# Encoder trunk on 8 cores: the input in two transfers, the rotary keys from unsplit operands, the squares on ScalarE

## The chip, the cores and the metric

The kernel runs on the 8 cores of one Trainium2 chip, without any traffic between the cores. Each core computes 64 of the 512 output tokens and everything those tokens need. The metric is the device time of the slowest core, in microseconds. The kernel before took 495.29 us, the median of two runs (495.13 and 495.45).

Each core has four computing engines with instruction streams of their own. TensorE (PE in the rows) multiplies matrices into PSUM, VectorE (DVE) does elementwise work and reductions, ScalarE (ACT) does scaled copies and functions, GpSimd (POOL) does elementwise work in SBUF. SyncE (SP) issues nearly all DMAs. They meet at semaphores only.

## The reference

A trunk of two pre-norm residual layers on 512 tokens of width 1024, in float32. The change lies in the very first stage of the first layer. What is computed there, cut to what matters:

```python
h = rmsnorm(x, ev_norm)                    # x * rsqrt(mean(x*x) + eps) * gain
z = h @ w_in
c_q, c_kv, k_pe, qkv_b = split(z)          # 256, 128, 32 and 1536 columns
q_a  = rmsnorm(c_q, q_norm) @ w_q_up       # compressed queries of mixer A
kv   = rmsnorm(c_kv, kv_norm) @ w_kv_up    # compressed keys and values of mixer A
k_pe = apply_rope(k_pe, cos_a, sin_a)      # the rotary key, shared by all heads of mixer A
# attention of mixers A and B, output projection, SwiGLU; then a layer with
# neighbourhood attention and a second SwiGLU; a final rmsnorm
```

The factor rsqrt(mean(x*x) + eps) belongs to a token, and every product with w_in is linear. So the kernel multiplies x times gain by w_in at once and applies the factor to the results.

## The kernel before, in words

**Layout.** Activations lie transposed: 128 of the 1024 channels on the partitions (8 such k tiles), tokens along the free axis. `x_all` holds the whole input of a core, 128 x 8 x 512, 2 MB. A core orders the tokens so that its own and its window (184, `W`) come first.

**Order of the work.** `SLOTS` is a list of weight chunks written out by hand; all engines walk through it in the same order, each doing in slot s its own share of the chunks around s. TensorE uses the chunk of slot s in `use`. The first slots are ckv 0, ckv 1 (compressed keys and values, 4 k tiles each), kpe 0 (rotary keys, all 8 k tiles, 64 columns: the 32 and the same 32 with halves swapped), cq 0 to 3 (compressed queries), vB 0 to 7 (values of mixer B, with vA 0 after vB 5), then the chunks A and B with the attention between them.

**Split products.** Where 512 tokens are multiplied, both operands are split into a high and a low float32r part, and `product` (L501 to L503) makes three one-pass matmuls in place of a float32 one. ScalarE writes the high parts (L866), VectorE the low ones (L1139 for weights, L1331 for the input); `split` is called in slots found by `_split_slot`, and TensorE waits for `w_lo_ready` and `xn_lo_done`. cq uses plain float32 operands: the raw chunk and `xq`, the input of the 184 tokens times gain, which GpSimd makes (L1508).

**The input's norm.** ScalarE squares four of the k tiles (L1006) and VectorE the other four (L1336). GpSimd adds them in four pairs (L1513), VectorE adds the rest (L1342). `first_norm` (L524), behind cq 1 on TensorE, sums over the partitions. ScalarE takes the root (L882), VectorE the reciprocal (L1148), `rms`. GpSimd then multiplies three rotary tables by `rms`: tK (L1517), tBk (L1519), tBq (L1521). VectorE goes on with the splits of the next vB chunks, then scales the compressed keys, `c_kv` (L1385), and queries, `c_q` (L1387). ScalarE squares c_kv (L1045). At the head of slot vB 2 TensorE turns `rms` into a column (L833) and sums those squares (L837); the queries' squares follow at the head of vB 3 (L841). The chain goes on through ScalarE's root, VectorE's reciprocal and `cn_kv`, GpSimd's low part (L1480), and is wanted by slot vA.

**Queues.** SyncE issues in order: gain, ckv 0, x tiles 0 and 1 as one DMA each, ckv 1, x tiles 2-3 and 4-5, kpe, x tiles 6-7, then the four cq chunks, the tables and the vB chunks. Weights land in eight raw places used in turn. SyncE waits for a place: for `w_lo_ready` where its last chunk was split, and for `chunk_used` where it was not, so everything behind such a wait is late with it.

Of the kernel before, what the change touches and what calls it, by code (L numbers as in the profile page):

```python
# [63 lines left out]
def _slots():  # L64
    s = [("ckv", 0), ("ckv", 1), ("kpe", 0)] + [("cq", i) for i in range(4)] + [("vB", k) for k in range(6)]
# [27 lines left out]
def split_cols(c):  # L93

    phase, i = CHUNKS[c]
    if phase == "A":
        return 4 * P, 5 * P
    if phase in ("ckv", "kpe", "vB", "vA", "u0", "d0") or (phase == "B" and i % 4 < 2) or (phase == "c" and i % 3 != 1):
        return 0, width(c)
    return None  # L100
# [90 lines left out]
for _c in SPLIT[3:]:  # L191
    SPLIT_AT.setdefault(_split_slot(_c), []).append(_c)
# [5 lines left out]
X_PARTS = [(0, 1), (1, 2), (2, 4), (4, 6), (6, 8)]  # L198
# [9 lines left out]
def build(nc, xT, gains, consts, tabK, tabA, tabB, tabBq, lnc, cmask, bias, fin_rows, streams, out):  # L208
    ctx = ExitStack()
    with ctx:  # L210
# [104 lines left out]
        with late:  # L315
# [32 lines left out]
        w_lo_ready, xn_lo_done, sq_dve, sq_summed, rms_done, rcol_done, c_done, cn_kv_done, cn_q_done, kpe_done, kpe_step, vB_dve, \  # L348
# [3 lines left out]
                "w_lo_ready xn_lo_done sq_dve sq_summed rms_done rcol_done c_done cn_kv_done cn_q_done kpe_done kpe_step vB_dve "  # L352
# [4 lines left out]
        xo_done, tab_done, sq_added, xq_done, cn_lo_done, ropeB_mul, norm_done, acc_done, srms_done, hid_done, bt_done, \  # L357
            zero_done = [sem(n) for n in (
                "xo_done tab_done sq_added xq_done cn_lo_done ropeB_mul norm_done acc_done srms_done hid_done bt_done "
# [87 lines left out]
        def _(sp):  # L447
# [25 lines left out]
            sp.dma_start(gain[:], gains).then_inc(gain_landed, 16)  # L473
            for n, (a, b) in enumerate(X_PARTS):
                if n in (0, 2, 4):
                    load(n // 2)
                sp.dma_start(x_all[:, a:b, :], xT[:, a:b, :]).then_inc(x_landed[n], 16)
            for c in range(3, len(CHUNKS)):
# [17 lines left out]
        def _(pe):  # L496
# [23 lines left out]
            def first_norm():  # L520

                pe.wait_ge(cst_landed, 16)
                pe.wait_ge(sq_summed, 3)
# [142 lines left out]

            def use(phase, i):

                c = CHUNK[phase, i]
                if split_cols(c):  # L670
# [3 lines left out]
                if phase == "ckv":  # L674
                    for j in range(4):
# [3 lines left out]
                elif phase == "kpe":  # L679
                    for k in range(KT):  # L680
                        last = product(ps[0:2 * ROPE, 1, :], tile(c, k, 2 * ROPE), xn(k, 0, S), k == 0, k == KT - 1)
                elif phase == "cq":
                    pe.wait_ge(xq_done, i + 1)
# [180 lines left out]
        def _(act):  # L864
# [134 lines left out]
            for k in range(KT):  # L999
# [3 lines left out]
                if k in (3, 7):  # L1003
                    split(k // 4 + 1)
            for k in range(0, KT, 2):
# [127 lines left out]
        def _(dve):  # L1133
# [194 lines left out]
            for k in range(KT):  # L1328
# [4 lines left out]
                if k in (3, 7):  # L1333
                    split(k // 4 + 1)
            for k in range(1, KT, 2):
                tt(sq[:, k, :], x_all[:, k, :], x_all[:, k, :], mul).then_inc(sq_dve, 1)  # L1336
            for n, (a, b) in enumerate(((0, 2), (4, 6), (0, 4))):
                if n < 2:
                    dve.wait_ge(sq_added, 2 * n + 2)
                else:  # L1340
                    dve.wait_ge(sq_summed, 2)
                tt(sq[:, a, :], sq[:, a, :], sq[:, b, :], add).then_inc(sq_summed, 1)  # L1342
            for s in range(NS):
# [44 lines left out]
                if past(s) == ("vB", 1):  # L1388
                    dve.wait_ge(tab_done, 1)
                    tt(kpe[NOPE:QA, 0, :], ps[0:ROPE, 1, :], tK[0:ROPE, :], mul)  # L1390
                    tt(kpe[NOPE:QA, 1, :], ps[ROPE:2 * ROPE, 1, :], tK[ROPE:2 * ROPE, :], mul).then_inc(kpe_step, 1)
# [84 lines left out]
        def _(pool):  # L1476
# [26 lines left out]
            pool.wait_ge(gain_landed, 16)  # L1503
            for j in range(4):
# [5 lines left out]
            for j in range(4):  # L1510
                pool.wait_ge(sq_act, j + 1)
                pool.wait_ge(sq_dve, j + 1)
                tt(sq[:, 2 * j, :], sq[:, 2 * j, :], sq[:, 2 * j + 1, :], add).then_inc(sq_added, 1)  # L1513

# [196 lines left out]
```

## Time and profile before

| | before |
|---|---|
| median of 2 runs | 495.29 us |
| the profiled execution's own time | 494.01 us |
| its span, slowest core (core 3) | 492.2 us |
| spans of the eight cores | 487.5 to 492.2 us |
| mean granted TensorE clock, eight cores | 0.951 to 0.961 of full |
| busy in the span: TensorE, VectorE, ScalarE, GpSimd | 92%, 55%, 45%, 23% |
| chain that ended last, largest shares | TensorE 61%, VectorE 12%, issue 11%, ScalarE 6% |
| moved by DMA | 106.61 MB, mean 217 GB/s |

The profiled execution took 1.28 us less than the median. Its span runs from the first instruction to the last on the slowest core, and 1.8 us lie outside it. Times in the rows are microseconds from the start of the span of the core named. A busy share says how long an engine had an instruction in it, not whether that mattered for the end; a matmul's end is modelled, so the pace of TensorE is read from one start to the next.

### The profile page before, as it was taken

What the parts mean: (1) busy time and instruction counts of PE and PEld (TensorE: products, weight loads), DVE (VectorE), ACT (ScalarE), POOL (GpSimd) and SP (SyncE); (2) the same over time, 40 slices, a digit from 0 to 9 for tenths busy, and PEclk for the clock granted to TensorE, in tenths of its full rate; (3) what the DMA queues carried; (4) which work ended last, traced back from release to release, by engine and by line L of the source; (5) the groups of instructions that cost most, each with busy time, mean ns of one, the idle gap of its engine ahead of it and who ended that gap; (6) DMA issues with size and microseconds to landing.
All of it is one profiled execution on the core that took longest, in us unless ns stands there. A gap on an engine that the chain in (4) does not pass through costs nothing.

```text
span 492.2 us, 7339 instructions; the slowest of 8 cores (487.5 to 492.2 us)
## 1 busy us (share of the span) xinstructions
PE 454.1 (92%) x2750; PEld 357.7 (73%) x2750; DVE 268.7 (55%) x424; ACT 222.3 (45%) x401; POOL 111.2 (23%) x95
## 2 busy tenths in 40 slices
PE   2898999999989979999999996999989999999994
PEld 1586876767768869999998896999979993333531
DVE  1978356466552285578867883666566652201100
ACT  3613555466463265466456553545555632300201
POOL 2541103232543022224554531011100000000000
PEclk9988999899999988899999997999999999989899
DMA  8973222120153689999766777877699998999970
GB/s 202 342 219 91 71 86 70 44 65 1 44 171 111 232 237 318 331 338 327 253 211 214 215 213 213 269 230 237 190 280 339 337 314 239 338 341 342 315 255 21
DMA packets 33602, 106.61 MB, mean 217 GB/s; under 512 B 3936, under 2 KB 5728, under 8 KB 33568
## 3 DMA queue, kind: packets, MB, share of 16 engines
q1 hardware_dynamic: 32832, 104.85, 67.2%
q10 hardware_dynamic: 736, 1.31, 0.8%
q8 instruction: 22, 0.36, 0.3%
q14 instruction: 12, 0.10, 0.1%
HBM read 105.88 MB, written 0.26 MB: 216 GB/s over the span
## 4 chain that ended last, share of the span: by engine, by line
PE 61%; DVE 12%; issue 11%; ACT 6%; POOL 5%; DMA 2%; SPq 1%; ACTq 1%; DVEq 0%; POOLq 0%
PE ps L664 13%; PE ps L508 12%; PE ps L509 5%; DVE w_lo L1139 4%; POOL hid L1559 4%; PE ps L501 3%; PE ps L503 3%; PE ps L502 3%; PE ps L733 3%; ACT w_hi L866 2%; DMA x_all<-in_xT 2%; PE ps L570 2%; PE ps L562 2%; PE ps L589 2%; PE ps L770 2%
## 5 line engine op out<-in xcount | busy, mean ns | idle before, releaser
L508 PE MATMUL ps<-xb,w_hi 128*128 128x368 f32 x240 | 74.9, 378 | 6.2 <-DVE xb L1243 3.1
L508 PE MATMUL ps<-xb,wf_hi 128*128 128x368 f32 x240 | 70.5, 365 | 0.5 <-DVE xb L1243 0.5
L509 PE MATMUL ps<-xb,w_lo 128*128 128x184 f32 x240 | 61.0, 254 | 0.0
L509 PE MATMUL ps<-xb,wf_lo 128*128 128x184 f32 x240 | 59.7, 249 | 0.0
L508 PEld LDWEIGHTS ps<-xb,w_hi 128*128 128x128 f32 x240 | 47.2, 196 | 10.5 <-DVE w_lo L1139 6.2
L1139 DVE TENSOR_TENSOR w_lo<-w_raw,w_hi 128x512 fp32r<-128x512 f32 (+2 forms) x37 | 37.1, 1009 | 22.0 <-ACT w_hi L866 21.9
L509 PEld LDWEIGHTS ps<-xb,w_lo 128*128 128x128 f32 x240 | 48.1, 200 | 0.0
L509 PEld LDWEIGHTS ps<-xb,wf_lo 128*128 128x128 f32 x240 | 46.7, 195 | 0.0
L508 PEld LDWEIGHTS ps<-xb,wf_hi 128*128 128x128 f32 x240 | 45.9, 191 | 0.7 <-DVE xb L1243 0.7
L1139 DVE TENSOR_TENSOR w_lo<-w_early,w_hi 128x1024 fp32r<-128x1024 f32 x21 | 25.6, 1223 | 20.2 <-ACT w_hi L866 20.2
L1139 DVE TENSOR_TENSOR wf_lo<-w_early,wf_hi 128x1024 fp32r<-128x1024 f32 x22 | 32.2, 1471 | 7.8 <-ACT wf_hi L866 7.8
L1484 POOL TENSOR_TENSOR p<-p,small 128x512 f32<-128x512 f32 x24 | 25.7, 1077 | 45.4 <-DVE small L1164 45.4
L866 ACT ACTIVATE w_hi<-w_raw 128x512 fp32r<-128x512 f32 (+2 forms) x37 | 27.0, 738 | 13.3 <-PE ps L503 5.3
L501 PE MATMUL ps<-xn_hi,w_hi 128*128 128x512 f32 (+1 forms) x48 | 22.0, 459 | 10.9 <-DVE xn_lo L1331 10.7
L1554 POOL TENSOR_TENSOR gated<-gated,rms_b 128x368 f32<-128x368 f32 x11 | 19.2, 1749 | 56.4 <-ACT gated L937 56.4
L508 PE MATMUL ps<-h,wf_hi 128*128 128x368 f32 x80 | 25.9, 390 | 4.1 <-DVE h L1139 3.9
L508 PE MATMUL ps<-h,w_hi 128*128 128x368 f32 x96 | 27.8, 360 | 0.6 <-DVE w_lo L1139 0.3
L866 ACT ACTIVATE wf_hi<-w_early 128x1024 fp32r<-128x1024 f32 x22 | 22.9, 1048 | 6.3 <-PE ps L509 6.3
L509 PE MATMUL ps<-h,w_lo 128*128 128x184 f32 x96 | 23.7, 247 | 0.0
L1559 POOL TENSOR_TENSOR hid<-hid,gated 128x368 f32<-128x368 f32 x11 | 21.0, 1912 | 11.4 <-DVE hid L1261 11.4
L733 PEld LDWEIGHTS ps<-o,w_raw 128*128 128x128 f32 x128 | 20.1, 190 | 3.9 <-issue 3.9
L733 PE MATMUL ps<-o,w_raw 128*128 128x184 f32 x128 | 21.4, 320 | 1.3 <-issue 0.7
(267 smaller groups left out, 1043.1 us busy)
## 6 DMA issues: line engine op xcount, KB each, us to landing
w_early<-in_w_u SPq DMA_DIRECT2D x36, 512.0 KB, 13.6
w_early<-in_w_d SPq DMA_DIRECT2D x24, 512.0 KB, 11.6
w_raw<-in_w_u SPq DMA_DIRECT2D x19, 512.0 KB, 6.5
w_early<-in_w_c SPq DMA_DIRECT2D x12, 512.0 KB, 6.5
w_raw<-in_w_d SPq DMA_DIRECT2D x11, 512.0 KB, 5.4
w_late<-in_w_u SPq DMA_DIRECT2D x10, 512.0 KB, 17.3
w_raw<-in_w_B SPq DMA_DIRECT2D x16, 256.0 KB, 2.7
w_raw<-in_w_eo SPq DMA_DIRECT2D x8, 512.0 KB, 4.9
```

Source lines behind the costliest of these rows:

```text
L501: mm(dst, lhs[0], rhs[0], start=first, stop=False, **kw)
L502: mm(dst, lhs[0], rhs[1], start=False, stop=False, **kw)
L503: return mm(dst, lhs[1], rhs[0], start=False, stop=final, **kw)
L508: mm(halves(dst[:, 0:2 * n], n), lhs[0], pair, start=first, stop=False, skip_group_check=True)
L509: return mm(dst[:, 0:n], lhs[1], pair[:, 0, :], start=False, stop=final, skip_group_check=True)
L664: mm(ps[0:NQ, bank, 0:n], lhs, w[:, 0:n], start=first, stop=final)
L733: last = mm(ps[:, m // 2, (m % 2) * W:(m % 2 + 1) * W], raw_tile(c, j), o[:, k, :], start=(k == 0 and m % 2 == 0), stop=(k == 7), skip_gro ...
L866: return nc.scalar.activation(out, in_, ACT.Copy, scale=scale)
L1139: return tt(out, full, high.bitcast(F32), sub)
L1484: tt(pu, pu, rden[:, t:t + 1].to_broadcast([P, n]), mul).then_inc(norm_done, 1)
L1554: tt(gated[:], gated[:], twice(rms_b[:]), mul).then_inc(srms_done, 1)
L1559: tt(hid[:], hid[:], gated[:], mul).then_inc(hid_done, 1)
```

## The change

It touches the first 60 us or so and nothing behind.

- The input comes in two DMAs of four k tiles (1 MB each), with the chunks kpe and ckv 0 ahead of both and ckv 1 behind them. Slots 1 and 2 change places: ckv 0, kpe 0, ckv 1.
- kpe is not split any more. GpSimd multiplies the raw chunk by the input's gain in place, ahead of the four `xq`. `rotary_keys` multiplies it by the raw input in plain float32. The first 256 tokens go to PSUM partitions 0 to 63 and the last 256 to partitions 64 to 127, as two matmuls of 256 columns, each 64 weight columns wide. The first four k tiles run ahead of ckv 0 and the last four in slot kpe, before ckv 1.
- VectorE reads the rotary keys from these two halves: four multiplications of 256 tokens and one addition instead of two of 512 and the addition.
- ScalarE makes all eight squares, VectorE adds them up one after the other. GpSimd's additions are gone.
- GpSimd multiplies tBk and tBq by `rms` behind the memset of qB in slot vB 5's share, no longer directly after tK.

```diff
-    s = [("ckv", 0), ("ckv", 1), ("kpe", 0)] + [("cq", i) for i in range(4)] + [("vB", k) for k in range(6)]
+    s = [("ckv", 0), ("kpe", 0), ("ckv", 1)] + [("cq", i) for i in range(4)] + [("vB", k) for k in range(6)]
...
-    if phase in ("ckv", "kpe", "vB", "vA", "u0", "d0") or ...
+    if phase in ("ckv", "vB", "vA", "u0", "d0") or ...
...
-X_PARTS = [(0, 1), (1, 2), (2, 4), (4, 6), (6, 8)]
+X_PARTS = [(0, 4), (4, 8)]
...                                                                          # SyncE
+            load(CHUNK["kpe", 0])
+            load(CHUNK["ckv", 0])
             for n, (a, b) in enumerate(X_PARTS):
-                if n in (0, 2, 4):
-                    load(n // 2)
                 sp.dma_start(x_all[:, a:b, :], xT[:, a:b, :]).then_inc(x_landed[n], 16)
-            for c in range(3, len(CHUNKS)):
+            for c in range(2, len(CHUNKS)):
...                                                                          # TensorE
-                pe.wait_ge(sq_summed, 3)
+                pe.wait_ge(sq_summed, KT - 1)
...
+            def rotary_keys(half):
+                c = CHUNK["kpe", 0]
+                pe.wait_ge(x_landed[half], 16)
+                pe.wait_ge(xq_done, 1)
+                for k in range(4 * half, 4 * half + 4):
+                    w = raw(c)[:, k * 2 * ROPE:(k + 1) * 2 * ROPE]
+                    for n in range(2):
+                        last = mm(ps[n * 2 * ROPE:(n + 1) * 2 * ROPE, 1, 0:S // 2], w, x_all[:, k, n * S // 2:(n + 1) * S // 2],
+                                  start=(k == 0), stop=(k == KT - 1))
+                return last
...
                 if phase == "ckv":
+                    if i == 0:
+                        rotary_keys(0)
+                    pe.wait_ge(w_lo_ready, SPLIT_NO[c] + 1)
...
                 elif phase == "kpe":
-                    for k in range(KT):
-                        last = product(ps[0:2 * ROPE, 1, :], tile(c, k, 2 * ROPE), xn(k, 0, S), k == 0, k == KT - 1)
+                    last = rotary_keys(1)
                 elif phase == "cq":
-                    pe.wait_ge(xq_done, i + 1)
+                    pe.wait_ge(xq_done, i + 2)
...                                                                          # ScalarE
-                if k in (3, 7):
-                    split(k // 4 + 1)
-            for k in range(0, KT, 2):
+                if k == 5:
+                    split(CHUNK["ckv", 1])
+            for k in range(KT):
                 nc.scalar.activation(sq[:, k, :], x_all[:, k, :], ACT.Square).then_inc(sq_act, 1)
...                                                                          # VectorE
-            for k in range(1, KT, 2):
-                tt(sq[:, k, :], x_all[:, k, :], x_all[:, k, :], mul).then_inc(sq_dve, 1)
-            for n, (a, b) in enumerate(((0, 2), (4, 6), (0, 4))):
...
-                tt(sq[:, a, :], sq[:, a, :], sq[:, b, :], add).then_inc(sq_summed, 1)
+            for k in range(1, KT):
+                dve.wait_ge(sq_act, k + 1)
+                if k > 1:
+                    dve.wait_ge(sq_summed, k - 1)
+                tt(sq[:, 0, :], sq[:, 0, :], sq[:, k, :], add).then_inc(sq_summed, 1)
...
-                    tt(kpe[NOPE:QA, 0, :], ps[0:ROPE, 1, :], tK[0:ROPE, :], mul)
-                    tt(kpe[NOPE:QA, 1, :], ps[ROPE:2 * ROPE, 1, :], tK[ROPE:2 * ROPE, :], mul).then_inc(kpe_step, 1)
+                    for n in range(2):
+                        ts, a = slice(n * S // 2, (n + 1) * S // 2), n * 2 * ROPE
+                        tt(kpe[NOPE:QA, 0, ts], ps[a:a + ROPE, 1, 0:S // 2], tK[0:ROPE, ts], mul)
+                        last = tt(kpe[NOPE:QA, 1, ts], ps[a + ROPE:a + 2 * ROPE, 1, 0:S // 2], tK[ROPE:2 * ROPE, ts], mul)
+                    last.then_inc(kpe_step, 1)
...                                                                          # GpSimd
+            pool.wait_ge(landed[raw_place(CHUNK["kpe", 0])[0]], LANDINGS[CHUNK["kpe", 0]])
+            w, g = raw(CHUNK["kpe", 0]).rearrange("p (k n) -> p k n", k=KT), gain[:, GAIN["ev"]:GAIN["ev"] + KT]
+            tt(w, w, g.unsqueeze(2).to_broadcast([P, KT, 2 * ROPE]), mul).then_inc(xq_done, 1)
...
-            for j in range(4):
-                pool.wait_ge(sq_act, j + 1)
-                pool.wait_ge(sq_dve, j + 1)
-                tt(sq[:, 2 * j, :], sq[:, 2 * j, :], sq[:, 2 * j + 1, :], add).then_inc(sq_added, 1)
...
-            tt(tBk[:], tBk[:], twice(rms[:]), mul).then_inc(tab_done, 1)
-            tt(tBq[:], tBq[:], twice(rms[:, 0:W]), mul).then_inc(tab_done, 1)
...
                     nc.gpsimd.memset(qB[:], 0.0).then_inc(zero_done, 1)      # behind past(s) == ("vB", 5)
+                    tt(tBk[:], tBk[:], twice(rms[:]), mul).then_inc(tab_done, 1)
+                    tt(tBq[:], tBq[:], twice(rms[:, 0:W]), mul).then_inc(tab_done, 1)
```

## Rows read from the trace of the kernel before

**Rows 1.** The chain that ended last, first 45 us: start, length, what.

```profile
5.34 10.22 DMA x_all<-in_xT
...
32.93 5.94 DVE w_lo L1139 x3
...
40.19 2.08 PE ps L837 x2
```

**Rows 2.** Timeline of GpSimd: start, length, instruction, idle before it.

```profile
11.43 0.80 POOL L1508 TENSOR_TENSOR xq<-x_all,gain 128x368 f32<-128x368 f32 x1 [1.09 <-DMA x_all<-in_xT]
13.22 0.93 POOL L1508 TENSOR_TENSOR xq<-x_all,gain 128x368 f32<-128x368 f32 x1 [0.99 <-DMA x_all<-in_xT]
15.69 0.99 POOL L1508 TENSOR_TENSOR xq<-x_all,gain 128x368 f32<-128x368 f32 x1 [1.54 <-DMA x_all<-in_xT]
...
33.08 1.53 POOL L1517 TENSOR_TENSOR tK<-tK,rms 64x512 f32<-64x512 f32 x1 [7.16 <-DVE rms L1148]
34.58 2.37 POOL L1519 TENSOR_TENSOR tBk<-tBk,rms 128x1024 f32<-128x1024 f32 x1
36.91 1.41 POOL L1521 TENSOR_TENSOR tBq<-tBq,rms 128x368 f32<-128x368 f32 x1
```

**Rows 3.** Timeline of TensorE, matmuls alone, 9 to 46 us.

```profile
9.46 0.76 PE L501 MATMUL ps<-xn_hi,w_hi 128*128 128x512 f32 x1 [9.46 <-DVE xn_lo L1331]
...
10.03 0.63 PE L502 MATMUL ps<-xn_lo,w_hi 128*128 128x512 f32 x1
...
10.45 0.63 PE L503 MATMUL ps<-xn_hi,w_lo 128*128 128x512 f32 x1
...
18.55 0.40 PE L503 MATMUL ps<-xn_hi,w_lo 128*128 128x512 f32 x1
...
24.53 3.19 PE L686 MATMUL ps<-xq,w_raw 128*128 128x184 f32 x16
27.55 1.27 PE L524 MATMUL ps<-sq,cst 128*128 128x512 f32 x2
...
31.52 0.59 PE L501 MATMUL ps<-w_hi,xn_hi 128*128 128x512 f32 x1
...
37.97 0.95 PE L833 MATMUL ps<-cst,rms 128*128 128x1 f32 x8
...
45.54 0.79 PE L841 MATMUL ps<-sq,cst 128*128 128x184 f32 x4
```

**Rows 4.** Timeline of TensorE at 458 us: two 64-column tiles, 256 columns each.

```profile
458.44 0.43 PE L664 MATMUL ps<-w_last,xP 128*64 128x256 f32 x1
458.45 0.44 PE L665 MATMUL ps<-w_last,xP 128*64 128x256 f32 x1
458.70 0.44 PE L664 MATMUL ps<-w_last,xP 128*64 128x256 f32 x1
```

**Rows 5.** Timeline of VectorE, 16 to 39 us.

```profile
16.34 1.55 DVE L1331 SCALAR_TENSOR_TENSOR xn_lo<-x_all,gain,xn_hi 128x512 fp32r<-128x512 f32 x2 [0.32 <-ACT xn_hi L866]
...
25.95 1.42 DVE L1342 TENSOR_TENSOR sq<-sq 128x512 f32<-128x512 f32 x2 [1.16 <-POOL sq L1513]
...
38.79 0.68 DVE L1385 TENSOR_TENSOR c_kv<-ps,rms 128x512 f32<-128x512 f32 x1
```

**Rows 6.** VectorE's three splits of 30 to 40 us: shortest, middle, longest, ns.

```profile
L1139 DVE TENSOR_TENSOR w_lo<-w_raw,w_hi x3: 628/1455/4100, 32.8 to 37.4; 128x512 fp32r<-128x512 f32 x3
```

**Rows 7.** Timeline of ScalarE, 15 to 20 us.

```profile
17.34 2.18 ACT L1006 ACTIVATE sq<-x_all 128x512 f32<-128x512 f32 x4
```

**Rows 8.** Stretches of core 3; the third figure from the end is the granted clock.

```profile
23.00:38.00 15.00, 15.00 (x66) 12.65 (x65) 12.20 (x9) 3.72 (x6) 7.84 (x5) 0.81 0.76 220
...
40.00:43.00 3.00, 2.81 (x5) 1.59 (x6) 1.87 (x3) 2.26 (x5) 0.00 (x0) 0.52 0.40 118
...
54.00:77.00 23.00, 23.00 (x105) 17.76 (x104) 9.57 (x19) 11.33 (x22) 2.08 (x2) 1.00 0.21 63
```

**Rows 9.** Stretch of core 5, with the same columns.

```profile
34.00:38.00 4.00, 4.00 (x23) 3.36 (x21) 4.00 (x2) 0.00 (x0) 4.00 (x3) 1.00 0.58 150
```

More of the change, by code:

```diff
@@ L97, in split_cols @@
         return 4 * P, 5 * P
-    if phase in ("ckv", "kpe", "vB", "vA", "u0", "d0") or (phase == "B" and i % 4 < 2) or (phase == "c" and i % 3 != 1):
+    if phase in ("ckv", "vB", "vA", "u0", "d0") or (phase == "B" and i % 4 < 2) or (phase == "c" and i % 3 != 1):
         return 0, width(c)
@@ L190 @@
 SPLIT_AT = {}
-for _c in SPLIT[3:]:
+for _c in SPLIT[2:]:
     SPLIT_AT.setdefault(_split_slot(_c), []).append(_c)
@@ L346, in build @@
                 "own_silu_done").split()]
-        w_lo_ready, xn_lo_done, sq_dve, sq_summed, rms_done, rcol_done, c_done, cn_kv_done, cn_q_done, kpe_done, kpe_step, vB_dve, \
+        w_lo_ready, xn_lo_done, sq_summed, rms_done, rcol_done, c_done, cn_kv_done, cn_q_done, kpe_done, kpe_step, vB_dve, \
             qA_step, qA_done, ropeB_done, kB_done, qB_done, min_done, rden_done, pt_dve, o_dve, res_high, res_done, xb_low, gate_sum, gate_done, up_done, \
@@ L351, in build @@
             own_hid_done, hP_done, own_summed, y_gained, fin_dve = [sem(n) for n in (
-                "w_lo_ready xn_lo_done sq_dve sq_summed rms_done rcol_done c_done cn_kv_done cn_q_done kpe_done kpe_step vB_dve "
+                "w_lo_ready xn_lo_done sq_summed rms_done rcol_done c_done cn_kv_done cn_q_done kpe_done kpe_step vB_dve "
                 "qA_step qA_done ropeB_done kB_done qB_done min_done rden_done pt_dve o_dve res_high res_done xb_low gate_sum gate_done up_done "
@@ L355, in build @@
                 "own_hid_done hP_done own_summed y_gained fin_dve").split()]
-        xo_done, tab_done, sq_added, xq_done, cn_lo_done, ropeB_mul, norm_done, acc_done, srms_done, hid_done, bt_done, \
+        xo_done, tab_done, xq_done, cn_lo_done, ropeB_mul, norm_done, acc_done, srms_done, hid_done, bt_done, \
             zero_done = [sem(n) for n in (
-                "xo_done tab_done sq_added xq_done cn_lo_done ropeB_mul norm_done acc_done srms_done hid_done bt_done "
+                "xo_done tab_done xq_done cn_lo_done ropeB_mul norm_done acc_done srms_done hid_done bt_done "
                 "zero_done").split()]
@@ L665, in own_product @@
                 return mm(ps[NQ:P, bank, 0:n], lhs, w[:, n:2 * n], start=first, stop=final)
+            def rotary_keys(half):
[8 more added lines that the diff above has]
+                return last
             def use(phase, i):
                 c = CHUNK[phase, i]
-                if split_cols(c):
+                if split_cols(c) and phase != "ckv":
                     pe.wait_ge(w_lo_ready, SPLIT_NO[c] + 1)
@@ L1332, in _ @@
                     op0=mul, op1=sub).then_inc(xn_lo_done, 1)
-                if k in (3, 7):
-                    split(k // 4 + 1)
-            for k in range(1, KT, 2):
-                tt(sq[:, k, :], x_all[:, k, :], x_all[:, k, :], mul).then_inc(sq_dve, 1)
-            for n, (a, b) in enumerate(((0, 2), (4, 6), (0, 4))):
[L1338 to L1341, printed above, removed]
-                tt(sq[:, a, :], sq[:, a, :], sq[:, b, :], add).then_inc(sq_summed, 1)
+                if k == 5:
+                    split(CHUNK["ckv", 1])
+            for k in range(1, KT):
[3 more added lines that the diff above has]
+                tt(sq[:, 0, :], sq[:, 0, :], sq[:, k, :], add).then_inc(sq_summed, 1)
             for s in range(NS):
```

## The prediction, made blind

> **What bounds the kernel now.** I read the page first: TensorE is busy 92% of the span, so the few places matter where it waits or runs slowly. The change ends before 60 us, so next came the chain of waits over the first 45 us, then each engine's timeline, then the granted clock by stretches. The chain has three things to look at [rows 1]. It begins with the input's DMAs, up to about 15.6 us. Behind the reciprocal of `rms` it runs through three weight splits on VectorE, 5.94 us, and from there over c_kv and its squares to L837 on TensorE at 40.19. TensorE starts at 9.46 and has work without a gap from there to 27.55, though its first matmuls are slow; it stands still once more, from the end of L833 at 38.92 to L837 [rows 1, 3]. Behind that pause its clock falls to the lower level, 1.2 GHz: granted 0.52 from 40 to 43 us [rows 8]. The three splits are one short, one middle and one very long one of 4.10 us [rows 6]. The long one starts as GpSimd's tK, tBk and tBq run back to back from 33.08 to 38.32 [rows 2], and ends half a microsecond behind tBk. So VectorE was held by GpSimd.
>
> **Arrival of the input.** The first new x DMA is complete after the same bytes as the third old x part (gain, two weight chunks, four k tiles): I take its arrival, 11.4 us [rows 2]. The old fourth part came at 13.2 with 0.5 MB more, the fifth at 15.7 with another 0.75 MB (kpe and two tiles) [rows 2]. The second new half stands 1 MB behind the first: 13.2 + 2.45 x 0.5/0.75 = 14.85. ckv 1 is 0.25 MB behind, at 15.7, and its high part can follow the sixth tile's without a pause. SyncE has four DMA issues fewer ahead of cq; nothing waits for them.
>
> **TensorE up to first_norm.** It used to start at 9.46; now it starts on the raw input at 11.4, since kpe's weights, the first chunk, are long there and GpSimd's one multiplication of them (128 x 512; tK of 64 x 512 took 1.53, rows 2; between 1 and 3 us) is done before 9. Two 64-column matmuls of 256 columns start 0.01 us apart and the next pair 0.26 behind [rows 4]: they run side by side. A k tile has two such passes. The clock starts low: 0.42 from one 512-column pass to the next at 10 us [rows 3], against 5.98/25 = 0.24 between 18.55 and 24.53 [rows 3]; I give the new passes the same prices, as the 0.26 of rows 4 is close to 0.24. The first half of the keys: 8 x 0.42 = 3.4, to 14.8. ckv 0: 12 x 0.24 = 2.9, to 17.7. Second half of the keys: 8 x 0.25 = 2.0, to 19.7. ckv 1: 2.9, to 22.6. cq 0 and 1: 27.55 - 24.53 = 3.0, to 25.6. Three changes between 64- and 128-column tiles: the old kpe chunk had two with an unbroken pace [rows 3], so nothing at the low end; at the high end a matmul's length less the pace, 0.40 - 0.24 = 0.16 each. I take 0.1 each. first_norm starts at **25.9** instead of 27.55, **1.65 us earlier**.
> The Trainium skill has a rule against this arrangement: changing the tiling mode drains TensorE ("TensorEngine Tiling (Array Packing)", Key Properties). By it the high end holds, and first_norm would be 0.2 us later.
>
> **The sum of squares.** The old fifth x part gave its two low parts 17.89 - 15.69 = 2.2 us after arrival [rows 2, 5]. Now four and a split follow each arrival, some 2.1 us more: to 19.1. ckv 1 wants its last tile at about 22, so it is covered by 2 us. ScalarE's squares, 0.54 each [rows 7], run from about 18.3 to 22.6; VectorE's seven additions, 0.71 each where GpSimd stands still [rows 5], from 19.4 to 24.4. first_norm at 25.9 covers this by 1.5 us; were it gone, each further microsecond of the second half's arrival would cost one.
>
> **Behind first_norm.** Root and reciprocal move by 1.65. Of the splits, the first stays 0.63; the second is held by tK alone (1.53 instead of 1.53 + 2.37) and takes 4.10 - 2.37 = 1.7; the third is free, 0.7. That is 3.1 instead of 5.94, **2.9 saved** [rows 1, 2, 6]. c_kv starts at 38.79 - 1.65 - 2.9 = 34.2 [rows 5], and L837 could start 1.4 later, as it did (38.79 to 40.19), at 35.6. TensorE gets there at: 25.9 + 3.97 (27.55 to 31.52) + 6.45 (31.52 to 37.97) = 36.3 for L833 [rows 3]. So the pause is gone and TensorE is the later by 0.7 us and the length of L833. From L833 to L841 it took 7.57 us [rows 3]; without pause and without the low clock it is L833 at about 0.6, L837 as long as L524's 1.1 (27.55 to ScalarE's root, an estimate from the 1.27 of its row less its tail), and 12 x 0.24: 4.6. L841 starts at 40.9 instead of 45.54: **4.65 us earlier**.
>
> **What moves at no price.** tBk and tBq, 3.8 us on GpSimd, come in slot vB 5's share. Their reader is the first key product of chunk B 1, over 15 us behind; splits of VectorE held meanwhile (at most 3.8 us) are made two or more slots ahead. VectorE's rotary keys take two instructions more; between nothing and 2 x 0.68, on a queue whose next product is wanted at vA, and c_kv comes 4.6 earlier there too. vB 2's load now waits for the use of kpe on SyncE, with vB 3, tM and x behind it: at 19.7 instead of about 14; its product is wanted after 36. From 54 to 77 us TensorE was busy all the time at granted 1.00 [rows 8], so nothing there gives more, and what follows hangs on TensorE or on places that it frees: I pass the 4.65 on whole. The profiled execution would take 494.0 - 4.7 = 489.3. It was 1.3 us under the median, so against the median of the runs: 495.3 - 4.7 = **490.6 us**. Its own range, with the arrival off by 1 us, the tile changes and about 1 us lost or won behind: 489.0 to 492.5.
>
> **Rivals.**
> *Earlier input.* From 11.4 to 15.7 came 1.25 MB, 0.29 MB/us [rows 2]. If fewer DMAs hold this rate from the start, 1.7 MB need 5.9 us, with some 2.7 us for issue and first bytes 8.6: 2.8 us earlier, all through. Gain 7.4, **487.9 us**. Against it: nothing in the issue order held the old first tiles back either, and they came late. The Trainium skill speaks for it: DMAs of 1 MiB and more are the ones that near full rate ("DMA: Bandwidth & Descriptors", Bandwidth). Chance 0.12.
> *Input in one piece.* Both halves share the engines and arrive together at 14.85. TensorE starts 3.4 later and has everything then. Gain 1.25, **494.0 us**. For it: the old parts overlapped with the cq chunks issued behind them. Chance 0.10.
> *The clock takes it back.* The granted clock was 0.81 from 23 to 38 us [rows 8], up to about where the pause begins. Without the pause 0.81 might go on to 77: a pass took 6.45/24 = 0.27 there and 0.24 before, 12% more, on 39 us 4.8. No gain, **495.4 us**. Against it: core 5 ran at granted 1.00 from 34 to 38 us with TensorE busy all 4 us before any pause [rows 9]. By the Trainium skill this rival would be the rule: 13/16 of the clock holds while three cores of a die run dense matmuls ("TensorE: Matmul & The Clock Gate", Part 1). The 23 us at 1.00 of rows 8 speak against it. Chance 0.12.
> *The tiles go one after the other.* In slots ckv 0 and kpe both tiles read the same 64 weight columns and one input tile, unlike in rows 4. If that makes them serial, the keys cost 3.4 + 2.0 more, 5.4 in all. This alone passes the gain: **496.0 us**, slower. It decides from a pair pace of about 0.48 us. Chance 0.03.
> *The change doesn't do what it says:* only half of the keys come first, the rest behind ckv 0; a start at the first half's arrival needs no more, so this has no price. 0.03 are left for what I haven't seen.
>
> **How the numbers follow.** Forecast 0.60, with 490.6. The range 487.0 to 494.5 takes in the forecast's own range, the earlier and the late input (0.82) and leaves out the clock, the serial tiles and the rest. 2% is 9.9 us, about what a measurement of this kernel can tell from no change. Only an earlier input with luck behind it gets there: faster 0.03. Slower by so much: 0.02. Within: 0.95.
>
> **What would show it.** Right: first matmul near 11.4, L524 near 25.9, the three splits within about 3.1 us, no idle time ahead of L837, L841 near 40.9, and the B stage earlier by the same. Wrong: a first x half far from 11.4; L524 released by VectorE's last addition; granted 0.81 far beyond 40; pairs of L664's kind not starting together; or a new pause in the attention, after which less than 4 us are left.

## The result, and the profile after

The changed kernel takes **489.49 us**, the median of 11 runs (487.92 to 495.47), beside 494.96 for the kernel before on the same chip (10 runs, 492.88 to 496.35). The ratio is **0.9891, 95% interval 0.9869 to 0.9912**: 4.3 to 6.5 us less. The profiled execution took 487.99 us with a span of 486.0 on core 3; the span before was 492.2. The forecast was 490.6 in a range of 487.0 to 494.5.

A program on eight cores falls in some executions into a second level, here some 10 us higher, and on two of the three chips of the experiments most executions lay there; so medians are compared with medians of the same chip, and traces with traces of cores that it did not touch.

The chain that ended last in the changed kernel (start, length, what):

```profile
2.12 8.29 DMA x_all<-in_xT
...
10.46 3.68 PE ps L675 x16
...
17.66 1.88 PE ps L675 x16
```

It leaves the input once and stays on TensorE up to 72 us; the links through VectorE's splits and ScalarE's squares [rows 1] are gone. In this view a piece starts where the one before it ends; the timeline has the starts. TensorE's timeline, matmuls alone:

```profile
10.46 3.68 PE L675 MATMUL ps<-x_all,w_raw 128*64 128x256 f32 x16 [10.46 <-DMA x_all<-in_xT]
14.07 0.80 PE L501 MATMUL ps<-xn_hi,w_hi 128*128 128x512 f32 x1
...
17.03 0.39 PE L502 MATMUL ps<-xn_lo,w_hi 128*128 128x512 f32 x1
17.26 0.40 PE L503 MATMUL ps<-xn_hi,w_lo 128*128 128x512 f32 x1
17.59 1.95 PE L675 MATMUL ps<-x_all,w_raw 128*64 128x256 f32 x16
19.47 0.50 PE L501 MATMUL ps<-xn_hi,w_hi 128*128 128x512 f32 x1
19.80 0.43 PE L502 MATMUL ps<-xn_lo,w_hi 128*128 128x512 f32 x1
20.06 0.43 PE L503 MATMUL ps<-xn_hi,w_lo 128*128 128x512 f32 x1
...
22.68 3.19 PE L700 MATMUL ps<-xq,w_raw 128*128 128x184 f32 x16
25.70 1.22 PE L524 MATMUL ps<-sq,cst 128*128 128x512 f32 x2
...
35.95 0.94 PE L847 MATMUL ps<-cst,rms 128*128 128x1 f32 x8
36.76 1.10 PE L851 MATMUL ps<-sq,cst 128*128 128x512 f32 x2
...
40.50 0.78 PE L855 MATMUL ps<-sq,cst 128*128 128x184 f32 x4
```

L847, L851 and L855 are the old L833, L837 and L841. A row with no bracket did not wait: L851 follows L847 at once, where the old L837 stood behind a pause [rows 1, 3]. L855 starts at 40.50 against 45.54 [rows 3], 5.04 us earlier. Over the eight cores this lead is 4.3 to 8.7 us with a median of 5.3, and the spans are shorter by 4.2 to 7.7 us with a median of 5.35: what is gained in front reaches the end.

Where the tile shape changes, the pace shows it: from 17.26 to 17.59 it is 0.33 us, with 0.23 ahead of it, and from 19.47 to 19.80 again 0.33, with 0.26 behind it.

VectorE and GpSimd around it, and the three splits behind `rms` alone (shortest, middle, longest, ns):

```profile
18.97 5.46 DVE L1353 TENSOR_TENSOR sq<-sq 128x512 f32<-128x512 f32 x7
...
27.68 3.35 DVE L1162 RECIPROCAL rms<-rms 128x512 f32<-128x512 f32 x1 [2.65 <-ACT rms L896]
30.95 2.91 DVE L1153 TENSOR_TENSOR w_lo<-w_raw,w_hi 128x512 fp32r<-128x512 f32 x3
33.78 0.68 DVE L1396 TENSOR_TENSOR c_kv<-ps,rms 128x512 f32<-128x512 f32 x1
```

```profile
L1153 DVE TENSOR_TENSOR w_lo<-w_raw,w_hi x3: 627/680/1761, 31.0 to 33.2; 128x512 fp32r<-128x512 f32 x3
```

```profile
10.55 1.56 POOL L1525 TENSOR_TENSOR xq<-x_all,gain 128x368 f32<-128x368 f32 x2 [4.31 <-DMA x_all<-in_xT]
13.90 2.00 POOL L1525 TENSOR_TENSOR xq<-x_all,gain 128x368 f32<-128x368 f32 x2 [1.80 <-DMA x_all<-in_xT]
31.18 1.53 POOL L1529 TENSOR_TENSOR tK<-tK,rms 64x512 f32<-64x512 f32 x1 [15.27 <-DVE rms L1162]
...
48.09 2.89 POOL L1550 TENSOR_TENSOR tBk<-tBk,rms 128x1024 f32<-128x1024 f32 x1
50.95 1.02 POOL L1551 TENSOR_TENSOR tBq<-tBq,rms 128x368 f32<-128x368 f32 x1
```

The longest split fell from 4.10 us [rows 6] to 1.76: only tK still holds it. The third fell from 1.46 to 0.68, since tBq held it too. The Trainium skill ("SBUF — State Buffer", SBUF: two separate sides) calls the port pair that VectorE and GpSimd share an exclusive lock, held for a whole instruction. The lengths agree with it: the long split began at 33.39 before and 31.50 after, and each ended about 0.55 us behind the GpSimd instruction that held it (tBk at 36.95, tK at 32.71).

**Where the rest of the span's 6.2 us is.** The chain now leaves TensorE for the first time at 72.33 us. The same place lies at 77.37 in the kernel before, so the lead is 5.04 still. Behind it come matmuls of cn_q (before, then after), and the five microseconds from there:

```profile
87.01 1.92 PE L708 MATMUL ps<-cn_q,w_raw 128*128 128x184 f32 x8 [1.86 <-ACT sw L866]
```

```profile
81.97 1.49 PE L722 MATMUL ps<-cn_q,w_raw 128*128 128x184 f32 x8 [1.85 <-ACT sw L880]
```

```profile
87.00:92.00 5.00, 4.99 (x27) 3.83 (x27) 3.58 (x8) 1.94 (x5) 2.59 (x3) 0.66 0.08 20
```

```profile
82.00:87.00 5.00, 5.00 (x34) 3.77 (x35) 3.48 (x8) 2.72 (x7) 2.55 (x3) 1.00 0.34 101
```

The same wait, 1.86 and 1.85 us, was followed by a granted clock (third figure from the end) of 0.66 before and 1.00 after. The first L570 of the next chunk stands at 92.17 against 85.55: 6.62 us. The lead was 8.0 us at 358 us and 6.2 at the end: at 411 us the changed kernel had a granted 0.79 over 8 us, where the kernel before had 1.00 in the same stage (419 to 427). Waits and orders are the same in both places. So 5.04 us are the change's and the rest of this one pair of traces is the clock's.

### The profile page after: what moved, and what is told of

Same layout as the page of the kernel before. It is cut to its first block, busy times and chain, and to the rows that moved or that the text cites. A ratio compares the mean times of both kernels' runs of the same rounds, so it can differ in the third digit from the quotient of the medians.

```text
span 486.0 us, 7358 instructions; the slowest of 8 cores (482.7 to 486.0 us)
## 1 busy us (share of the span) xinstructions
PE 451.0 (93%) x2758; PEld 357.5 (74%) x2758; DVE 263.6 (54%) x425; ACT 223.6 (46%) x404; POOL 105.7 (22%) x92
## 4 chain that ended last, share of the span: by engine, by line
PE 63%; issue 12%; DVE 10%; POOL 6%; ACT 6%; DMA 2%; ACTq 0%; SPq 0%; DVEq 0%; POOLq 0%
PE ps L664 14%; PE ps L508 11%; PE ps L509 5%; POOL hid L1571 4%; PE ps L501 4%; PE ps L502 4%; PE ps L503 4%; DVE w_lo L1153 3%; PE ps L747 3%; ACT w_hi L880 2%; PE ps L570 2%; PE ps L562 2%; PE ps L589 2%; DMA x_all<-in_xT 2%; PE ps L784 2%
## 5 line engine op out<-in xcount | busy, mean ns | idle before, releaser
L508 PE MATMUL ps<-xb,wf_hi 128*128 128x368 f32 x240 | 71.9, 370 | 0.5 <-DVE xb L1257 0.5
L509 PEld LDWEIGHTS ps<-xb,wf_lo 128*128 128x128 f32 x240 | 47.8, 199 | 0.0
L1153 DVE TENSOR_TENSOR w_lo<-w_raw,w_hi 128x512 fp32r<-128x512 f32 (+2 forms) x36 | 33.4, 933 | 23.4 <-ACT w_hi L880 23.3
L880 ACT ACTIVATE w_hi<-w_early 128x1024 fp32r<-128x1024 f32 x21 | 21.8, 1046 | 1.0 <-PE ps L509 1.0
```

Source lines behind the costliest of these rows:

```text
L508: mm(halves(dst[:, 0:2 * n], n), lhs[0], pair, start=first, stop=False, skip_group_check=True)
L509: return mm(dst[:, 0:n], lhs[1], pair[:, 0, :], start=False, stop=final, skip_group_check=True)
L880: return nc.scalar.activation(out, in_, ACT.Copy, scale=scale)
L1153: return tt(out, full, high.bitcast(F32), sub)
```

## The experiments

**The changed kernel again, and the two things it does.** These kernels ran on three chips (two or more each together). `r0_changed_again` is the changed kernel itself.

> The changed kernel again, as it is, on the chip of this call, so that the variants beside it can be compared with it and not only with the kernel before. Both theories (that the front's 5 us reach the end, and that the granted clock differs by chip and run and hides them): ratio to the kernel before 0.989 by the first, anywhere from 0.98 to 1.00 with a different granted clock in the trace by the second.

Measured: 481.69 us against 488.01 for the kernel before, ratio 0.9865 (0.9847 to 0.9883). The gain of 6.3 us is a little above the first one of 5.5; the intervals overlap. The granted clock was 0.99 to 1.00 over the stretch from 20 to 170 us on this chip, and L855 starts at 38.59 instead of 40.50 (37.88 to 38.87 over the eight cores, median 38.5). That is the reference for the traces that follow.

Where a comparison of whole times has no interval, a second one helps: the median span of only those cores whose mean granted clock was 0.97 or more, over all executions of a kernel. For the kernel before it is nearly the same on the three chips. The number of cores that entered is in brackets.

| kernel | chip of e1 to e4 | chip of r0, e5 to e7 | chip of t1 to t4 |
|---|---|---|---|
| before | 484.9 (54) | 484.7 (92) | 485.2 (50) |
| changed | | 477.5 (32) | |
| the tables alone | 480.7 (38) | | 480.7 (40) |
| all but the tables | 480.4 (50) | | 481.6 (34) |
| one tile | 482.3 (34) | | 481.8 (36) |
| old squares | | 482.6 (48) | |
| four parts | | 476.8 (32) | |
| weights behind the input | | | 479.2 (38) |
| with warm-up matmuls | 477.8 (24) | 477.2 (12) | |

By it the whole change is worth 7.2 us where the clock is high.

**One part alone: the tables.** The kernel before, with two lines moved:

```diff
             pool.wait_ge(tB_landed, 16)
-            tt(tBk[:], tBk[:], twice(rms[:]), mul).then_inc(tab_done, 1)
             pool.wait_ge(tBq_landed, 16)
-            tt(tBq[:], tBq[:], twice(rms[:, 0:W]), mul).then_inc(tab_done, 1)
...
                     nc.gpsimd.memset(qB[:], 0.0).then_inc(zero_done, 1)
+                    tt(tBk[:], tBk[:], twice(rms[:]), mul).then_inc(tab_done, 1)
+                    tt(tBq[:], tBq[:], twice(rms[:, 0:W]), mul).then_inc(tab_done, 1)
```

> The kernel before with one part of the change alone: tBk and tBq are multiplied by rms behind the memset of qB, no longer right behind tK. Theory (GpSimd holds VectorE's second split): the three splits behind the reciprocal take 3.1 us instead of 5.94, c_kv starts at 35.9 instead of 38.79, its squares are ready at 37.3, before TensorE has done L833, so the pause ahead of L837 and the low clock behind it are gone and L841 starts at 42.6 instead of 45.54: 2.9 us faster, ratio 0.994. Rival (the gain is all in TensorE's shorter front, up to first_norm): first_norm does not move here, so nothing is gained, ratio 1.000.

> The kernel before with one part of the change: the scaling of tBk and tBq moved to vB 5's share, nothing else. It is measured together with its complement (the changed kernel with these two scalings left where they were) and with the one-tile form, so that the three share their runs of the kernel before. Theory A, the splits behind rms are held by GpSimd and the scalings are what holds them: the three splits take about 3.0 us here, L837 follows L833 without a pause, and the kernel is 3 to 4.5 us under the kernel before, ratio 0.991 to 0.994. Rival B, two changes are needed at once: with first_norm at its old place the pause goes only in part and the ratio is 0.996 or above.

Measured: 495.16 us against 499.41 on the first chip, without an interval; on the second 494.88 against 500.21, **ratio 0.992 (0.9885 to 0.9955)**. TensorE of core 7 of the second run (granted clock 0.988), and VectorE's splits:

```profile
26.83 1.10 PE L524 MATMUL ps<-sq,cst 128*128 128x512 f32 x2
...
35.88 0.95 PE L833 MATMUL ps<-cst,rms 128*128 128x1 f32 x8
36.69 1.10 PE L837 MATMUL ps<-sq,cst 128*128 128x512 f32 x2
```

```profile
31.95 2.92 DVE L1139 TENSOR_TENSOR w_lo<-w_raw,w_hi 128x512 fp32r<-128x512 f32 x3
```

The splits take 2.92 us instead of 5.94 and the pause ahead of L837 is gone, with the input's order and the squares as they were. Two moved lines carry 2.2 to 5.8 us by the interval, and 4.2 and 4.5 us by the table. L841 stands at 40.43 on this core, which is the earliest of the eight; their median is 41.1, 2.6 us behind that of the changed kernel's L855 at a like clock. That is the share of all the other parts together, and it is there at first_norm already. Theory A holds.

**Its complement: all but the tables.** The changed kernel with tBk and tBq scaled right behind tK (the same two lines moved back).

> The changed kernel with that part undone: tBk and tBq right behind tK again. Theory: the three splits take 5.9 us instead of 2.91, c_kv starts at 36.7, TensorE is ready for the squares at 36.8 and waits until about 38.1, its clock falls, and L855 starts near 43.2 instead of 40.50: 2.7 us of the 5.4 are lost, ratio 0.9945. Rival: the shorter front carries the gain and the tables cost nothing, ratio 0.989 as the changed kernel.

> The changed kernel with tBk and tBq scaled where the kernel before does it, right behind tK. Theory A: the three splits take 6 us again, TensorE waits some 2 us ahead of L851 and runs at the lower clock behind it. Of the 6 us of the whole change the splits' part is then lost: 3 us for the pause and up to 2 more for the low clock, so it lies 1 to 2.5 us under the kernel before, ratio 0.995 to 0.998. Rival B: the earlier x and the earlier first_norm carry the gain by themselves, and the ratio is 0.990 or below.

Measured: 494.77 against 499.41, and 496.64 against 500.21 us. TensorE and the splits in the first of these runs:

```profile
25.82 1.02 PE L524 MATMUL ps<-sq,cst 128*128 128x512 f32 x2
...
38.22 2.08 PE L851 MATMUL ps<-sq,cst 128*128 128x512 f32 x2 [2.48 <-ACT sq L1059]
...
44.71 0.78 PE L855 MATMUL ps<-sq,cst 128*128 128x184 f32 x4
```

```profile
30.87 6.03 DVE L1153 TENSOR_TENSOR w_lo<-w_raw,w_hi 128x512 fp32r<-128x512 f32 x3
```

The splits take 6.03 again and TensorE waits 2.48. L851 itself takes 2.08 us, which is 1.10 elsewhere: the clock has fallen (granted 0.50 from 38 to 43 us). L855 stands at 44.71 against 38.59 in the changed kernel, 6.1 us later, of which 3.4 are there at L851 (38.22 against 34.85) and 2.7 come behind it. This core is the latest of the eight: they lie between 40.74 and 44.71, with a median of 43.2, and on three of them next to nothing comes on top of the wait. The expected mechanism is there in both runs. Of the sizes, the second run lies 3.6 us under the kernel before, where 1 to 2.5 were expected, and the table has 3.6 and 4.5. So the other parts without the tables are worth about as much as the tables alone.

**The pair of tiles.** The rotary keys as one matmul of 512 columns in one 64-column tile:

```diff
-                    for n in range(2):
-                        last = mm(ps[n * 2 * ROPE:(n + 1) * 2 * ROPE, 1, 0:S // 2], w, x_all[:, k, n * S // 2:(n + 1) * S // 2],
-                                  start=(k == 0), stop=(k == KT - 1))
+                    last = mm(ps[0:2 * ROPE, 1, :], w, x_all[:, k, :], start=(k == 0), stop=(k == KT - 1))
```

> The changed kernel with the rotary keys in one 64-column tile: one float32 matmul of 512 tokens for each k tile instead of two of 256 side by side (VectorE then reads them as in the kernel before). Theory (the two tiles run side by side): each half takes twice the passes; the first half, which spans the low clock, about 5.2 us instead of 3.68, the second 3.6 instead of 1.88; first_norm moves from 25.70 to about 29.0, and 3.2 of the 5.4 us are lost, ratio 0.9955. Rival (unsplitting alone is the saving, the tiles don't matter): ratio 0.989.

> The changed kernel with the rotary keys as one 512-column matmul a k tile in one 64-column tile, in place of two of 256 columns side by side. If the pairs run side by side, as their 0.01 us starts say, each k tile costs twice as much here: 8 x 0.25 = 2.0 us in the half that runs at the higher clock and some 3.0 in the first, less what the clock's earlier rise gives back, so 4 to 5 us more in front. TensorE has no other slack there, so the kernel should be 3.5 to 5 us over the changed one: ratio to the kernel before 0.994 to 0.998. Rival: the first half is bound by the start of the clock and not by columns, and the second half is covered by the wait for the sum of squares; then under 2 us are lost, ratio under 0.991.

Measured: 497.69 against 499.41, and 496.43 against 500.21 us. TensorE in the second:

```profile
11.09 6.15 PE L674 MATMUL ps<-x_all,w_raw 128*64 128x512 f32 x8 [11.09 <-DMA x_all<-in_xT]
...
20.17 3.65 PE L674 MATMUL ps<-x_all,w_raw 128*64 128x512 f32 x8
...
42.66 0.78 PE L853 MATMUL ps<-sq,cst 128*128 128x184 f32 x4
```

The halves take 6.15 and 3.65 us against 3.68 and 1.95 for the pairs: 4.2 us more, and L853 is 4.1 behind the L855 of the changed kernel, of which 0.35 is a later arrival of the input. So tiles that share their weight columns and input tile run side by side here, and the rival of serial tiles is refuted by a price that it would have had to show in the changed kernel. The whole times have no interval; by the table the loss is 4.3 to 4.8 us.

**The squares.** The changed kernel with the old division of squares and additions over three engines (the diff's ScalarE, VectorE and GpSimd lines on `sq` undone).

> The changed kernel with the squares and their sums as before: ScalarE squares four k tiles, VectorE four, GpSimd adds pairs, VectorE the rest. Theory (GpSimd and VectorE hold each other in this part too): from the end of the last low part at 18.97 the sum takes 8.9 us as in the kernel before, to about 27.9, so TensorE waits for it 2.2 us ahead of first_norm and first_norm starts near 27.9 instead of 25.70; the splits behind stay at 2.9 us. 2.2 us of the 5.4 are lost, ratio 0.9935. Rival (the sum is hidden behind TensorE either way): first_norm at 25.7, ratio 0.989.

Measured: a ratio to the kernel before of 0.9973 (0.9938 to 1.0009), from executions of 485.42, 485.54, 485.96 and 489.6 us against 488.01. The ratio of the changed kernel stands for 6.6 us; 5.3 of them are gone, with 2.7 to 7.9 left open by the two intervals. The table has 5.1 of 7.2. TensorE, VectorE and GpSimd:

```profile
28.42 2.04 PE L524 MATMUL ps<-sq,cst 128*128 128x512 f32 x2 [4.12 <-DVE sq L1356]
```

```profile
23.97 1.74 DVE L1356 TENSOR_TENSOR sq<-sq 128x512 f32<-128x512 f32 x1 [2.39 <-POOL sq L1533]
26.86 1.42 DVE L1356 TENSOR_TENSOR sq<-sq 128x512 f32<-128x512 f32 x2 [1.15 <-POOL sq L1533]
```

```profile
19.92 6.91 POOL L1533 TENSOR_TENSOR sq<-sq 128x512 f32<-128x512 f32 x4 [3.88 <-DVE sq L1350]
```

```profile
26.00:34.00 8.00, 5.58 (x15) 4.57 (x16) 4.76 (x4) 2.24 (x4) 0.82 (x1) 0.57 0.51 155
```

GpSimd's four additions last to 26.83. In the kernel before they ended at 25.92 and TensorE had work until 27.55. Here TensorE is through with cq 1 at 24.3 and waits 4.12 us. first_norm comes at 28.42 instead of 25.07, and the granted clock over the next microseconds is 0.57. L847 is then 6.1 us late (40.15 against 34.04): 3.35 for the wait and 2.8 for the clock. I had expected 2.2 us in all. The prediction said of this cover that each microsecond without it would cost one. The wait alone did cost that, and behind it the lower clock took between nothing and 2.9 us more over the eight cores, 2.8 on this one.

**The input in four parts.** `X_PARTS = [(0, 2), (2, 4), (4, 6), (6, 8)]`, and `rotary_keys` waits for each part.

> The changed kernel with the input in four DMAs of two k tiles (order of everything else kept), the rotary keys waiting for each part by itself. Theory (TensorE's start hangs on the first part and the front of the clock's rise is the same length): first matmul near 8.8 instead of 10.46, ckv 0 at about 12.6 instead of 14.1, TensorE ready for first_norm near 24.2, held by VectorE's additions at 24.4; 1.3 us more gained, ratio 0.9865. Rival (one large DMA is what makes the input early): the second pair of tiles comes after 10.5 and the last one after 14.5, first_norm at 25.7 or later, ratio 0.989 to 0.991.

Measured: 480.45 us, ratio 0.9835 (0.9816 to 0.9855), beside 481.69 and 0.9865 (0.9847 to 0.9883) for the changed kernel. On the core shown TensorE starts at 10.27 instead of 10.74 and L855 at 38.16 instead of 38.59. Over the eight cores the start is at 8.39 to 10.87 (median 9.5) instead of 10.23 to 11.23 (10.8), and L855 at 37.7 instead of 38.5 in the median. So four transfers of 0.5 MB are not slower than two of 1 MB; the earliest part comes some 1.3 us sooner, and 0.8 of them are left at L855. The table has 0.7 us for the whole kernel; the 1.2 of the medians are within what the two intervals leave open. It is the fastest version that was run.

**The weights behind the input.** The four parts again, with ckv 0 issued behind the second part:

```diff
-            load(CHUNK["ckv", 0])
             for n, (a, b) in enumerate(X_PARTS):
+                if n == 2:
+                    load(CHUNK["ckv", 0])
...                                        # ScalarE and VectorE
-            split(0)
...
+                if k == 3:
+                    split(CHUNK["ckv", 0])
```

> The changed kernel with the input in four parts of two k tiles, and with the first ckv chunk issued behind the second part instead of ahead of the first, its split behind the fourth tile's high part. The rotary keys need no ckv chunk, so its 0.26 MB move out of their way. Theory: TensorE's start hangs on the bytes ahead of it; at the 0.29 MB/us seen in the trace the first part comes 0.9 us earlier, TensorE starts near 9.4 and not at 10.3, and first_norm comes up to 0.6 us earlier, where the sum of squares (24.0 us) takes over as the bound. Ratio 0.980 to 0.984, at or up to 0.6 us under the form with four parts alone (0.9835). Rival: the parts arrive by a fixed delay from their issue and not by bytes; then the start stays at 10.3, and the late ckv chunk holds TensorE behind the first half of the keys, so it is up to 1 us slower than that form.

Measured: 493.81 us against 500.21. The ratio on record, 0.9675, compares two executions at a granted clock of 0.98 (482.89 and 483.66) with four at 0.95 to 0.98, so it says nothing of the change. By the table this order is 2.4 us slower than the form with four parts. ScalarE, then TensorE:

```profile
9.82 1.28 ACT L881 ACT_TABLE_LOAD   x1 [9.82 <-DMA x_all<-in_xT]
11.12 2.56 ACT L881 ACTIVATE xn_hi<-x_all,gain 128x512 fp32r<-128x512 f32 x4
```

```profile
9.89 3.35 PE L676 MATMUL ps<-x_all,w_raw 128*64 128x256 f32 x16 [9.89 <-DMA x_all<-in_xT]
16.51 0.79 PE L502 MATMUL ps<-xn_hi,w_hi 128*128 128x512 f32 x1 [3.26 <-DVE w_lo L1155]
```

TensorE does start earlier, at 9.89, then waits 3.26 us for the low part of ckv 0, and L856 comes at 41.70, 3.5 behind the form with four parts (4.0 in the median of the cores). The rival had TensorE held there, but by the late chunk and for at most 1 us; neither theory named the cause. In the changed kernel ScalarE's table load stands at 1.19, ahead of the first split and its wait for the weights. With the split moved, the automatic load waits for the input together with the first scaled copy, and its 1.28 us fall on the path. The Trainium skill has the same figure, about 1283 ns ("ScalarE: Activation LUTs", What ACT_TABLE_LOAD costs). And the split itself came behind four high and four low parts, 15.17 us on VectorE. How the 3.26 us divide between the load and the later split was not separated, and whether the order pays with both in better places was not tried.

**Warm-up matmuls.** TensorE's first matmuls take about twice their later time (L501 0.80 at 14.07 and 0.40 later in the changed kernel), as they would at the lower level, though the granted clock reads 1.00 there. So matmuls on constants were put ahead of them: 12 of 256 columns at once, and in a second kernel 6 behind GpSimd's first result.

```diff
+            pe.wait_ge(cst_landed, 16)
+            for _ in range(12):
+                mm(ps[:, 7, 0:2 * P], ident, cst[:, 0:2 * P], start=True, stop=True)
```

> The changed kernel with 12 extra float32 matmuls of 256 columns on the identity and the ones, into a PSUM bank that is not in use yet, between the landing of the constants (about 3.2 us) and the arrival of the input; their result is overwritten. Theory (the low clock costs the first 4 us): the first half of the keys takes 1.9 us instead of 3.68 and ckv 0 starts at the high clock, TensorE is ready for first_norm 2 us earlier, VectorE's additions hold it at about 24.4 instead of 25.70, and 1.3 us more are gained, ratio 0.9865. Rival (the granted clock of 0.81 then comes earlier by as much as TensorE is dense earlier, and takes it back): ratio 0.989, with 0.81 from about 15 us on instead of 19.5.

> As the kernel with 12 extra matmuls ahead of the input, but with 6, which start only when the scaled rotary weights are ready (about 6.2 us). In the run with 12 the front was shorter as expected, and four cores had granted 0.81 from about 30 us on to 170 us, 15 us lost in all. Theory A (a longer dense stretch from the start brings on the long stretch at 0.81, whatever the chip): half the extra work makes it rarer or shorter, time between the changed kernel and 1.03 of it. Theory B (that was this chip's state, not the extra matmuls): the same clock as the changed kernel on the same chip, and up to 1.3 us faster than it.

Measured: 509.93 us against 499.41 with twelve, and 498.33 (497.87 to 498.93) against 481.69 for the changed kernel with six. The front did what was wanted: with six the first half of the keys takes 1.95 us (11.13 to 13.08) instead of 3.68. But the granted clock (stretches of core 7 with six, then of core 7 of the changed kernel):

```profile
20.00:170.00 150.00, 149.17 (x678) 114.50 (x678) 78.59 (x153) 71.22 (x148) 40.18 (x37) 0.81 0.32 95
```

```profile
20.00:170.00 150.00, 144.19 (x783) 112.61 (x782) 87.30 (x163) 76.38 (x158) 40.35 (x37) 0.99 0.40 117
```

For 150 us the clock stays at 0.81 on all eight cores of this trace, and 678 matmuls are done in the time of 783. In the six executions with six matmuls, 8, 6, 4, 6, 6 and 6 of the cores had a mean clock of 0.93 or less. Those cores took 494.7 to 496.9 us and the others 475.0 to 478.5, so the whole loss is in the clock. With twelve, on the other chip, 2 to 6 cores were so low in each of seven executions; in the trace it was cores 2 to 5 (0.82 or 0.83 from 20 to 170 us), two of each die. Fewer extra matmuls did not make it rarer, as Theory A expected; but the two kernels ran on different chips, and what decides it was not found. Nor did the faster front pay where the clock stayed high: first_norm came at 25.18 instead of 25.07, held for 0.16 us by VectorE's sum, and the table has 477.2 beside 477.5.

## Why the prediction was right, and which steps missed

**The bound, and the splits.** Three held splits, 5.94 us, were to fall by 2.9; they fell to 2.91, by 3.03. That GpSimd holds them was read from two rows, and the tables alone and their complement show it from both sides: 2.92 and 6.03 us. The pause ahead of L837 went as forecast; the third split came to 0.68 as in the sum, the second to 1.76 (1.7 forecast). L847 stands at 35.95 (36.3 forecast), L855 at 40.50 (40.9), and the lead of 5.04 us (4.65) is passed on whole to 72 us.

**A reading that was wrong.** The prediction has TensorE at work without a gap from 9.46 to 27.55. The trace of the kernel before has two waits in it that its rows leave out:

```profile
12.88 0.50 PE L501 MATMUL ps<-xn_hi,w_hi 128*128 128x512 f32 x1 [0.28 <-DVE xn_lo L1331]
15.50 0.47 PE L501 MATMUL ps<-xn_hi,w_hi 128*128 128x512 f32 x1 [0.96 <-DVE xn_lo L1331]
```

The sum does not use them, as it adds up the new front by itself. But they are part of why the front got shorter: TensorE starts 1.0 us later than before and reaches first_norm 1.85 us earlier, and 1.24 us of that are these two waits.

**The arrival missed.** The first half was put at 11.4 and came at 10.46, the second at 13.79 instead of 14.85. The step that failed takes the arrival of the third old x part, since the same bytes are complete then: it gave an arrival about 1 us too late for both on this core. Over the eight cores the first half came between 10.24 and 11.50 us with a median of 10.6, so on two of them it was near the forecast. In part this is the rival of the earlier input, which took 2.8 us all through. The 2.7 us for issue and first bytes in that rival's price stand in no row of this case. The four parts show that the size of the transfers is not the reason: they were no slower than the halves. What is the reason stays open.

**The clock missed the other way.** From the first matmul to first_norm 14.5 us were forecast and 15.24 measured. The first ckv half took 3.52 us and not 2.9, as its first passes are still slow (0.80 for the first, 0.40 later), and ckv 1 3.21 and not 2.9, as the clock was 0.81 from 20 us on. The keys took 3.61 and 1.88 us where 3.4 and 2.0 stood. The 0.1 us for each change of tile shape is about right: the two changes in the rows above take 0.10 and 0.07 more than the pace beside them. It is not shown that the shape alone is the reason, as the old kpe chunk, 64 wide as well but split, kept its pace (18.55 to 18.79). The misses of +0.94 and -0.75 nearly cancel, and that is luck: first_norm at 25.70 with 25.9 forecast. The single number is better than its terms.

**The sum of squares.** 19.1 to 24.4 on VectorE was forecast, 18.97 to 24.43 measured, ahead of first_norm by 1.3 us. The old form ended at 28.3 in its own run and took most of the gain (0.9973). What I had wrong was the price of the uncovered case: first_norm later by 3.35 us brought up to 2.9 more in lower clock.

**The rival of the clock.** It would have held 0.81 to 77 us. Stretches of the changed kernel:

```profile
26.00:34.00 8.00, 8.00 (x35) 6.76 (x34) 6.32 (x5) 2.24 (x4) 1.53 (x1) 0.81 0.91 270
34.00:40.00 6.00, 6.00 (x29) 4.76 (x28) 4.67 (x9) 2.87 (x5) 0.00 (x0) 0.97 0.72 203
40.00:60.00 20.00, 20.00 (x91) 16.42 (x90) 11.38 (x14) 9.67 (x16) 5.86 (x4) 1.00 0.22 58
```

It rose at some 35 us with TensorE busy without a gap, so no pause was needed to bring it back, and the rival falls for this kernel. But the kernels with warm-up matmuls show that it is a real price: its 0.81 lasted to 170 us.

**What was passed over at no price.** tBk and tBq took 3.9 us from 48.09 and held one short split there (0.98 us at 50.16 for 128 columns); TensorE did not wait. vB 2's late load and the two extra rotary products caused no wait either.

## What to carry to other kernels

Where a short elementwise instruction takes several times its usual length, as the split of 0.68 us that took 4.10, look at what GpSimd runs in that time and ask who needs it first. Two moved lines brought about as much as all the rest of the change (4.2 and 4.5 us beside 3.6 and 4.5, of 7.2 together). A wait of TensorE costs its length and can bring a low clock behind it, here from nothing to nearly as much again, by the core (0 to 2.9 us behind 3.5), so one core's trace does not give its price. A part that only keeps a cover, like the squares, can be worth as much as the part that makes the gain. And before an instruction is moved on ScalarE, look for the table load that stands ahead of it.

## What the runs showed of the hardware that I had not expected

- Six matmuls ahead of the input turned 150 us of granted 1.00 into 0.81 on four to eight of the cores in each execution (+16.6 us), while the same dense work without them ran at 0.81 for 15 us only or not at all. The Trainium skill ("TensorE: Matmul & The Clock Gate", Part 1) says that the 13/16 clock takes a whole die and holds while three of its cores run dense matmuls; the 150 us agree with it; the rise at 35 us under full load does not, nor does a die with two cores at 0.82 and two at 1.00, as in the trace with twelve.
- The same kernel had a mean granted clock of 0.956 on one chip and 0.984 on another, 489.49 against 481.69 us, more than the change is worth.
- The same wait of 1.86 us was followed by a granted 0.66 in one trace and 1.00 in another.
- Pairs of 64-column tiles that share weight columns and input tile take half of what one tile takes for the same work: 1.95 us for 16 matmuls against 3.65 for 8 of twice the columns.
